# Mixture-of-experts steps: gate/up products in three parts, with the neighbouring step's turn and down products between them

## The diff under test

In TensorE's step s the gate/up products are cut into three parts, of 2, 2 and 4 slices. Between the first and the second stands the turn of the hidden row of step s - 1, which before stood at the end of step s - 1; between the second and the third stand `down(s - 1)` and `token_turn(s + 1)`. Step 0 does its gate/up products and the token turn of step 1 ahead of the plan of steps, and the last step's turn and down products follow behind the loop. The down weights of an expert are split in two halves rather than at once, the counts of their semaphores with them. ScalarE's and VectorE's steps take the new order: first what belongs to step s - 1 (hidden row's split, gate/up weights' splits, eviction), then the next step's tokens, then SiLU or the multiplication of step s, with the halves of the down split around it.

```diff
@@ scalar
-            def down_high(n):
-                buf = n % 2 if isinstance(n, int) else bass.ds(n % 2, 1)
-                act.wait_ge(dn_landed, n + 1)
-                act.activation(dn_hi[:, buf], dn_raw[:, buf], ACT.Copy).then_inc(dn_hi_made.sem, 1)
+            def down_high(n, k):
+                buf, part = (n % 2 if isinstance(n, int) else bass.ds(n % 2, 1)), slice(k * D, (k + 1) * D)
+                act.activation(dn_hi[:, buf, part], dn_raw[:, buf, part], ACT.Copy).then_inc(dn_hi_made.sem, 1)
...
             def step(s, r):
                 j = r % 2
-                plan = splits_of(act, s)
+                if not first(s):
+                    plan = splits_of(act, s - 1)
+                    hidden_high(s - 1)
+                    with act.If(plan % 2 > 0):
+                        n = plan // 4 + 2
+                        act.wait_ge(gu_landed, n + 1)
+                        for half in range(2):
+                            up_high(n, half)
+                    evict(s - 1, out[:, 1 - j, :])
+                tokens_high(s + 1, 1 - j)
+                if not first(s):
+                    with act.If(plan % 2 > 0):
+                        n = plan // 4 + 2
+                        act.wait_ge(dn_landed, n + 1)
+                        down_high(n, 0)
                 up_made.wait(act, s)
                 hid_made.wait(act, s - 1)
                 act.activation(silu, bank(psum, 2 + j)[:, 0:DE], ACT.Silu, scale=slot_wr[:, 1, bass.ds(s, 1)]).then_inc(silu_made.sem, 1)
-                tokens_high(s + 1, 1 - j)
-                with act.If(plan % 2 > 0):
-                    n = plan // 4 + 2
-                    act.wait_ge(gu_landed, n + 1)
-                    for half in range(2):
-                        up_high(n, half)
-                hidden_high(s)
                 if not first(s):
-                    evict(s - 1, out[:, 1 - j, :])
-                    with act.If(plan // 2 % 2 > 0):
-                        down_high(plan // 4 + 1)
+                    with act.If(plan % 2 > 0):
+                        down_high(plan // 4 + 2, 1)
 
             def last(used):
+                hidden_high(used - 1)
                 evict(used - 1, last_out)
@@ tensor
-            def up(s, j, n):
+            def up(s, j, n, k0, k1):
                 buf = bass.ds(n % 2, 1)
-                hid_made.wait(pe, s - 2)
-                for half in range(2):
-                    xT_hi_made.wait(pe, 2 * s + half)
-                    xT_lo_made.wait(pe, 2 * s + half)
-                    gu_hi_made.wait(pe, n * 2 + half)
-                    gu_lo_made.wait(pe, n * 2 + half)
-                    h = half * KH
-                    mm = product(pe, bank(psum, 2 + j), lambda k: (xT_hi[:, j, h + k, :], xT_lo[:, j, h + k, :]),
-                                 lambda k: (gu_hi[:, buf, h + k], gu_lo[:, buf, h + k]), KH, first=half == 0, last=half == 1)
-                mm.then_inc(up_made.sem, 1)
+                half = k0 // KH
+                if k0 == 0:
+                    hid_made.wait(pe, s - 2)
+                xT_hi_made.wait(pe, 2 * s + half)
+                xT_lo_made.wait(pe, 2 * s + half)
+                gu_hi_made.wait(pe, n * 2 + half)
+                gu_lo_made.wait(pe, n * 2 + half)
+                mm = product(pe, bank(psum, 2 + j), lambda k: (xT_hi[:, j, k0 + k, :], xT_lo[:, j, k0 + k, :]),
+                             lambda k: (gu_hi[:, buf, k0 + k], gu_lo[:, buf, k0 + k]), k1 - k0, first=k0 == 0, last=k1 == KD)
+                if k1 == KD:
+                    mm.then_inc(up_made.sem, 1)
...
-                dn_hi_made.wait(pe, n)
-                dn_lo_made.wait(pe, n)
+                dn_hi_made.wait(pe, n * 2 + 1)
+                dn_lo_made.wait(pe, n * 2 + 1)
...
             def step(s, r):
                 if not first(s):
                     pair = experts_of(pe, s)
-                    up(s, r % 2, pair // NE)
-                token_turn(s + 1, (r + 1) % RING)
-                if not first(s):
+                    up(s, r % 2, pair // NE, 0, KH // 2)
+                    hidden_turn(s - 1)
+                    up(s, r % 2, pair // NE, KH // 2, KH)
                     down(s - 1, pair % NE)
-                hidden_turn(s)
+                    token_turn(s + 1, (r + 1) % RING)
+                    up(s, r % 2, pair // NE, KH, KD)
+
+            def last_step(used):
+                hidden_turn(used - 1)
+                down(used - 1, experts_of(pe, used) % NE)
...
-            up(0, 0, 0)
+            up(0, 0, 0, 0, KH)
+            token_turn(1, 1)
+            up(0, 0, 0, KH, KD)
             pe.wait_ge(plan_made, 1)
-            over_steps(pe, step, lambda used: down(used - 1, experts_of(pe, used) % NE))
+            over_steps(pe, step, last_step)
@@ vector
             def step(s, r):
                 j = r % 2
-                plan = splits_of(dve, s)
+                if not first(s):
+                    plan = splits_of(dve, s - 1)
+                    hidden_low(s - 1)
+                    if isinstance(s, int) and s == 1:
+                        up_low(1, 1)
+                    with dve.If(plan // 2 % 2 > 0):
+                        down_low(plan // 4 + 1, 1)
+                    with dve.If(plan % 2 > 0):
+                        for half in range(2):
+                            up_low(plan // 4 + 2, half)
+                tokens_low(s + 1, 1 - j)
+                if first(s):
+                    for k in range(KF):
+                        down_low(0, k)
+                if isinstance(s, int) and s == 1:
+                    for k in range(KF):
+                        down_low(1, k)
                 silu_made.wait(dve, s)
                 hidT_made.wait(dve, s - 1)
                 dve.scalar_tensor_tensor(hid, silu, slot_wr[:, 0, bass.ds(s, 1)], bank(psum, 2 + j)[:, DE:], ALU.mult,
                                          ALU.mult).then_inc(hid_made.sem, 1)
-                tokens_low(s + 1, 1 - j)
-                if first(s):
-                    up_low(1, 1)
-                with dve.If(plan % 2 > 0):
-                    for half in range(2):
-                        up_low(plan // 4 + 2, half)
-                hidden_low(s)
-                if first(s):
-                    down_low(1)
-                else:
-                    with dve.If(plan // 2 % 2 > 0):
-                        down_low(plan // 4 + 1)
+                if not first(s):
+                    with dve.If(plan % 2 > 0):
+                        down_low(plan // 4 + 2, 0)
...
-            over_steps(dve, step, lambda used: None)
+            over_steps(dve, step, lambda used: hidden_low(used - 1))
```

More of the change, by code:

```diff
@@ L1729, in load_down @@
             def load_down(i):
-                dn_hi_made.wait(sp, i - 2)
-                dn_lo_made.wait(sp, i - 2)
+                dn_hi_made.wait(sp, 2 * i - 3)
+                dn_lo_made.wait(sp, 2 * i - 3)
                 sp.dma_start(dn_raw[:, i % 2], io["w_dn"][i], max_dma_last_dim=4 * D).then_inc(dn_in[i % 2], DMA)
@@ L1958, in _ @@
             act.wait_ge(evicted, 3 * KD)
-            down_high(0)
+            act.wait_ge(dn_landed, 1)
+            for k in range(KF):
+                down_high(0, k)
             act.wait_ge(e_shifted, 1)
             act.activation(ratio[:, :], ratio[:, :], ACT.Exp).then_inc(e_exped, 1)
-            down_high(1)
+            act.wait_ge(dn_landed, 2)
+            for k in range(KF):
+                down_high(1, k)
             tokens_high(0, 0)
@@ L2242, in over_last, with down_low @@
                 return a.unsqueeze(2).broadcast_to([P, a.shape[1], n])
[L2244 to L2247, removed]
+            def down_low(n, k):
+                buf, part = (n % 2 if isinstance(n, int) else bass.ds(n % 2, 1)), slice(k * D, (k + 1) * D)
+                dn_hi_made.wait(dve, n * 2 + k)
+                dve.tensor_tensor(dn_lo[:, buf, part], dn_raw[:, buf, part], dn_hi[:, buf, part].bitcast(F32),
+                                  ALU.subtract).then_inc(dn_lo_made.sem, 1)
             dve.wait_ge(squared, KD)
@@ L2375, in step @@
                                          ALU.mult).then_inc(hid_made.sem, 1)
-                tokens_low(s + 1, 1 - j)
-                if first(s):
-                    up_low(1, 1)
-                with dve.If(plan % 2 > 0):
-                    for half in range(2):
-                        up_low(plan // 4 + 2, half)
-                hidden_low(s)
-                if first(s):
-                    down_low(1)
-                else:
-                    with dve.If(plan // 2 % 2 > 0):
-                        down_low(plan // 4 + 1)
+                if not first(s):
+                    with dve.If(plan % 2 > 0):
+                        down_low(plan // 4 + 2, 0)
             dve.wait_ge(first_asked, 1)
-            down_low(0)
             up_low(1, 0)
             dve.wait_ge(slots_made, 1)
-            over_steps(dve, step, lambda used: None)
```

(1 more changed line is left out.)

## What the kernel has to compute

```python
def hier_moe(h, w_rg, b_rg, w_re, b_re, w_gate, w_up, w_down):
    """Top-1 expert group, then top-2 experts within it; gate = p(group) * renormalised p(expert)."""
    ...
    combine = jnp.sum(jax.nn.one_hot(eidx, N_EXPERTS, dtype=jnp.float32) * top_w[..., None], axis=1)
    a = jnp.einsum("nd,edf->nef", h, w_gate)
    bu = jnp.einsum("nd,edf->nef", h, w_up)
    hid = jax.nn.silu(a) * bu * combine[..., None].astype(h.dtype)
    return jnp.einsum("nef,efd->nd", hid, w_down)
```

## Where the time went without the edit

| what | before |
| --- | --- |
| time, median of 3 runs | 956.01 us (955.7 to 956.21) |
| profiled execution: time / span | 956.22 us / 954.3 us |
| granted TensorE clock, mean share | 0.982 |
| busy: PE / DVE / ACT / POOL | 95% / 48% / 37% / 24% |

### Profiler output for the unedited kernel

How to read it: one execution, slowest core, us unless ns; L and a number is a source line. 1 busy time by engine, 2 the same in 40 slices (tenths; PEclk the granted TensorE clock), 3 DMA queues, 4 the chain that set the end, 5 groups by cost and what they waited for, 6 DMA issues and landing times. The chain is left out here.

```text
span 954.3 us, 16252 instructions
## 1 busy us (share of the span) xinstructions
PE 910.1 (95%) x5417; PEld 820.8 (86%) x5418; DVE 460.3 (48%) x842; ACT 356.2 (37%) x614; POOL 225.8 (24%) x241
## 2 busy tenths in 40 slices
PE   7899999999899999999999999999899999999993
PEld 6677776787898999999999999999887888888882
DVE  5587876433222222222232245443887768587550
ACT  5656655200232112111121141221436667566551
POOL 2434322344220000000000020000043356354552
PEclk9799999999999999999999999999899999999997
DMA  7221320300201201101011016963438898989733
GB/s 243 91 84 50 100 69 6 88 1 1 102 1 67 68 33 53 46 33 66 33 37 62 22 66 196 321 227 110 147 126 286 288 321 281 325 243 341 239 53 45
DMA packets 59247, 118.57 MB, mean 124 GB/s; under 512 B 9357, under 2 KB 34637, under 8 KB 59184
## 3 DMA queue, kind: packets, MB, share of 16 engines
q1 hardware_dynamic: 50672, 100.10, 30.6%
q0 software_dynamic: 7488, 17.85, 8.2%
q10 hardware_dynamic: 1040, 0.00, 0.1%
HBM read 105.37 MB, written 23.00 MB: 135 GB/s over the span
## 5 line engine op out<-in xcount | busy, mean ns | idle before, releaser
L1411 ACT ACTIVATE gate<-psum 128x352 f32<-128x352 f32 x48 | 22.2, 464 | 209.9 <-PE psum L73 209.9
L71 PE MATMUL psum<-w_hi,hT_hi 128*128 128x512 f32 (+3 forms) x224 | 84.1, 376 | 4.7 <-DVE hT_lo L1037 2.0
L2183 DVE TENSOR_TENSOR hT_lo<-room,hT_hi (+1 forms) x32 | 72.1, 2290 | 16.5 <-ACT hT_hi L1880 16.5
L73 PE MATMUL psum<-w_hi,hT_lo 128*128 128x512 f32 (+3 forms) x224 | 80.1, 357 | 0.0
L72 PE MATMUL psum<-w_lo,hT_hi 128*128 128x512 f32 (+3 forms) x224 | 79.9, 357 | 0.0
L71 PE MATMUL psum<-hT_hi,x_xT_hi 128*128 (+1 forms) x192 | 77.6, 404 | 1.2 <-DVE x_xT_lo L2337 0.9
L71 PE MATMUL psum<-hT_hi,w_hi 128*128 128x352 f32 x240 | 77.5, 323 | 0.0
L72 PE MATMUL psum<-hT_lo,w_hi 128*128 128x352 f32 x240 | 77.0, 321 | 0.0
L73 PE MATMUL psum<-hT_hi,w_lo 128*128 128x352 f32 x240 | 77.0, 321 | 0.0
L72 PE MATMUL psum<-hT_lo,x_xT_hi 128*128 (+1 forms) x192 | 75.2, 392 | 0.0
L73 PE MATMUL psum<-hT_hi,x_xT_lo 128*128 (+1 forms) x192 | 75.2, 392 | 0.0
(11 more groups left out here) (347 smaller groups left out, 2326.7 us busy)
## 6 DMA issues: line engine op xcount, KB each, us to landing
room<-in_w_gu SPq DMA_DIRECT2D x16, 2048.0 KB, 11.8
dn_raw<-in_w_dn SPq DMA_DIRECT2D x16, 1024.0 KB, 7.1
g_w_raw<-in_w_ab SPq DMA_DIRECT2D x15, 768.0 KB, 4.3
xT_chunk<-in_xT SPq DMA_DIRECT2D x8, 528.0 KB, 3.8
x_in<-in_x SPq DMA_DIRECT2D x8, 512.0 KB, 3.7
out_y<-y SPq DMA_DIRECT2D x8, 512.0 KB, 3.2
hn_rows<-squares SPq DMA_DIRECT2D x8, 512.0 KB, 3.2
o_w_raw<-in_w_out_t SPq DMA_DIRECT2D x7, 512.0 KB, 6.7
```

The source lines that it names most:

```text
L71: eng.matmul(out, lh, rh, start=first and k == 0, stop=False)
L73: mm = eng.matmul(out, ll, rh, start=False, stop=last and k == nk - 1)
L1411: act.activation(gate[:, (ab + c) % 2, :], bank(psum, gate_pair(ab, c))[:, 0:TC], ACT.Sigmoid).then_inc(gated.sem, 1)
L2183: dve.tensor_tensor(gu_lo[:, buf, ks], gu_raw[:, buf, ks], gu_hi[:, buf, ks].bitcast(F32), ALU.subtract).then_inc(gu_lo_made.sem, 1)
```

## Forecast, written ahead of the run

TensorE was taken to pace the expert steps. Terms 5.5 (hidden turn) + 0.5 (first steps) - 2.1 (tail) + 1 (closer splits) = +4.9 us; forecast 960.5 us, between 954.5 and 965.5.

## Timing with the edit

Change in run time: +1.7%.

| what | before | after |
| --- | --- | --- |
| time, median | 955.86 us (954.84 to 956.21, 4 runs) | 973.29 us (971.93 to 974.15, 4 runs) |
| ratio, 95% interval | | 1.0172 (1.0154 to 1.019) |
| profiled execution: time / span | 956.22 / 954.3 us | 971.93 / 969.9 us |
| granted TensorE clock, mean share | 0.982 | 0.983 |
| busy: PE / DVE / ACT / POOL | 95% / 48% / 37% / 24% | 95% / 48% / 37% / 21% |

The change costs 17.4 us. TensorE is still shown as 95% busy. Intervals of 22 steps between hidden turns show where the time went: before, the turn at 726.76 and the one 22 steps later at 934.88 are 9.46 us a step; after, those at 716.79 and 941.32 are 10.21 us a step. That is 16.4 us, where the spans differ by 15.6 us; all that lies outside these intervals was 0.8 us shorter (954.3 - 208.1 = 746.2, 969.9 - 224.5 = 745.4).

A forecast was written before the change was run, and what follows sets the result against it.

The forecast's parts named there:

- the steps had nothing to win: TensorE in the 24 expert steps: it sets the pace with only a few single waits, so reordering gains nothing in steady steps.
- The turn of the hidden row: TensorE, each step: only six products hide SiLU and multiplication, so the turn waits; 22 steps x 0.25 us = 5.5 us lost.
- The turn's own two splits fit under the next six products: Between hidden turn and down products: splitting the turned hidden row is hidden by six TensorE products, so no loss was added.
- The halved down splits fit around the SiLU: Down-weight splits in each step: no loss of their own; 1 us added for splits closer to users in new-expert steps.
- The first steps and the tail: First steps: 0.9 us wait goes, down splits delay VectorE, +0.5 us; tail: last scatter goes out near 942.6, -2.1 us.
- The strongest way to the other side: Hidden row arrives in time, first steps gain 0.9 us, scatter 2 to 3 us: 952.5 us; faster overall had chance 0.13.

## Afterwards

### Why the prediction was wrong

The prediction was 960.5 us, between 954.5 and 965.5, slower with a chance of 0.65. The direction was right; the time, 973.29 us, lies outside the range, and the loss was 17.4 us where 4.9 us had been summed (which on 956.0 us gives 960.9, not 960.5).

**The main cause of the measured outcome** is the new order of work: TensorE, which paced the steps almost without a pause at 9.5 us each, now reaches three consumers before the other engines have made their inputs, and a step takes 10.2 us. By the distances between TensorE's instructions, 16 us of the loss are such gaps (18 us after, 2 us before): 9.7 us at the down products, 5.1 us around the hidden row's turn (2.2 us before, at the gate/up products that stood behind it), 3.3 us at the next gate/up products. Order alone gives most of it back: with three parts, halved down splits and all added waits kept, but the down products moved behind the third part, ScalarE's eviction and down splits behind the SiLU, and VectorE's token split put between the halves of an expert's weight split, the kernel took 959.31 us, a ratio to before of 1.003 (1.0013 to 1.0047) against 1.0172 for the change. That kernel's gaps are 4 us; without the gaps 22 steps take 206.9 us before, 207.3 us after the change and 207.6 us in it, so the three parts as such cost TensorE under 1 us.

**That the steps had nothing to win** held nearly: the gaps before were 2.2 us in 23 steps, and half of that stood in the first.

**The turn of the hidden row was to wait 0.25 us in each of 22 steps, 5.5 us.** Right in mechanism; that the size is near is partly luck. The turn waited in 13 of 23 steps and not in all. In the step read here the row was ready 0.06 us before the turn started (848.90, 848.96), and the turn was only 0.1 us late; but the product behind it came 0.34 us after it (849.30), against 0.13 us before the change:

```profile
821.63 0.38 PE L2066 MATMUL psum<-ident,y 128*128 128x128 f32 x2
...
821.76 0.48 PE L71 MATMUL psum<-hT_hi,x_xT_hi 128*128 x1
```

In all, the gaps around the turn are 5.1 us in 23 steps, 0.22 us each, 0.7 us of it a wait of the second turn behind the first steps' down splits. With 1.03 us of other work put ahead of the turn they are 0.

**"The turn's own two splits fit under the next six products": this step failed, and it is the largest term.** It was put at nothing, and the down products' gaps were 9.7 us. By bare durations it would have fitted: turn, ScalarE's copy and VectorE's subtraction are about 1.2 us, the six products 1.4 us. But from the turn's start to the first down product the first 23 steps took 1.79 us at the least and 2.71 us at the most. In the step read here it was 2.44 us (848.96 to 851.40): 0.44 + 0.38 + 0.42 us of work and 1.2 us of hand-overs. VectorE began 0.62 us after ScalarE had ended, since its queue held the load of the step's plan into registers ahead of that subtraction; with the load put behind it, it began 0.04 us after. TensorE began 0.55 us after VectorE had ended. VectorE's part is that large in six of the 23 steps only, and in ten it is under 0.05 us; TensorE's is 0.53 to 0.57 us in all of them. Before the change such a delay stood under other products and cost nothing. With 1.03 us of other work put ahead of the down products, their gaps fell from 9.7 us to none and the kernel to 966.44 us.

What fills TensorE's 0.55 us stands in the trace. Between VectorE's end (850.85) and the first weight load for the down products (851.39) the queue of weight loads runs four instructions one behind the other, at 850.90, 851.00, 851.14 and 851.25. The first three (line, queue, operation, count: shortest/median/longest in ns, first and last start):

```profile
L122 PEldq EVENT_SEMAPHORE  x2: 51/51/51, 850.9 to 851.1; - x2
L122 PEldq FUSED_REGOPS  x1: 78/78/78, 851.0 to 851.0; - x1
```

The four are the waits for the five things that the down products need; the one for VectorE's half comes first, and only when it is met do the others follow, though what they wait for was ready. The turn's wait for its row sits on its own weight load, which starts 0.05 us after the row. In the tail before the change the same products waited for the eviction, the last wait in their list, and started 0.21 us after its end at 936.59:

```profile
935.57 1.02 ACT L1932 ACTIVATE y<-psum 128x1024 f32<-128x1024 f32 x1
935.71 0.42 DVE L2366 TENSOR_TENSOR hT_lo<-psum,hT_hi 128x256 fp32r<-128x256 f32 x1 [1.75 <-ACT hT_hi L1927]
936.80 0.49 PE L71 MATMUL psum<-x_dn_hi,hT_hi 128*128 x1 [1.54 <-ACT y L1932]
...
938.30 0.40 PE L71 MATMUL psum<-x_dn_hi,hT_hi 128*128 x1
```

So with VectorE's half as the last wait the hand-over would be some 0.3 us shorter, an estimate from 0.55 and 0.21 us; no run tried it.

**"The halved down splits fit around the SiLU", with 1 us allowed for splits that come closer to their users.** That term was too small as well: the gaps ahead of the gate/up products alone were 3.3 us. What was missed is that VectorE, 48% busy over the span, has almost no free time in a step with a new expert. Its stretch of such a step before, and of one after (us; busy time of PE, PEld, DVE, ACT, POOL, then granted clock, DMA share, GB/s):

```profile
793.00:802.40 9.40, 9.40 (x48) 7.80 (x47) 8.71 (x7) 7.56 (x8) 3.85 (x5) 1.00 0.88 235
```

```profile
859.40:869.80 10.40, 10.33 (x50) 7.85 (x49) 9.31 (x9) 8.76 (x10) 3.67 (x5) 1.00 0.92 327
```

8.71 of 9.40 us, and 9.31 of 10.40. The old order put the tokens' split ahead of the 4.5 us of weight splits; the new one puts it behind them. On so full a queue three repairs of one wait made another. With the token turn put ahead of the hidden row's turn, the wait for the tokens' low part grew to 12.1 us and the time to 978.75 us. With the token split put earlier on VectorE instead, the wait for the hidden row grew to 9.3 us and the time to 977.04 us. With VectorE's plan load put behind its split of the hidden row, the gaps ahead of the gate/up products grew to 9.8 us and the time to 975.08 us.

**The first steps and the tail were put at +0.5 and -2.1 us**, together -1.6 us. They gave between -0.8 and +0.4 us, by which stretches are counted as the 22 steps. The last scatter, as predicted, no longer waited for the one before it: it started 0.9 us behind the last eviction, where it had been 3.7. But that eviction came later than the 1.2 us that were allowed. From the last gate/up product to the eviction's end it took 9.46 us (950.13 to 959.59); before, 10.03 us (930.97 to 941.00), with a token turn and one more group of down products in it, which took 3.7 us. That is 3.1 us more for the same work. 1.2 us of it are TensorE's clock. Its granted share after, in the stretches around the waits for the turn and for the down products (columns as above):

```profile
950.00:952.00 2.00, 0.64 (x4) 0.21 (x3) 0.48 (x1) 0.47 (x1) 0.64 (x2) 1.00 0.66 59
952.00:954.00 2.00, 0.32 (x2) 0.08 (x2) 0.42 (x1) 0.38 (x1) 0.00 (x0) 0.92 0.96 182
954.00:956.00 2.00, 1.86 (x4) 1.50 (x5) 0.00 (x0) 0.00 (x0) 0.00 (x0) 0.50 0.11 21
```

TensorE was busy for 0.64 us and then 0.32 us of 2 us each, and then had half its clock, 1.2 instead of 2.4 GHz: six products took 2.72 us (954.14 to 956.86), where the same six took 1.50 us before (936.80 to 938.30). The Trainium skill (TensorE: Matmul & The Clock Gate, What's actually happening) calls the low level the idle engine's default, which activity releases; the trace agrees, with 0.50 behind the two waits and 0.98 from 957 us on.

**The strongest way to the other side**, a hidden row in time and 952.5 us, did not happen: the row came in time in ten of 23 steps only, and the down products came late, by 0.04 to 0.91 us, in all of them.

### What to carry to other kernels

Where one engine paces a loop without a pause, price a new order by the full path of each hand-over, not by the durations in it: what stands ahead of the instruction in the producing queue (a register load, a branch, another split), and what the consumer's queue does between its wait and its first instruction. Here 1.2 us of work needed 1.8 to 2.7 us. Then count the busy time of the helping engines in the worst step and not over the span; one at 93% there, as VectorE was before the change, may serve one consumer earlier only by serving another later, as with the three moves above. And look for small gaps by start-to-start distances, since overlapping instructions hide them from the waits view.

### What the runs showed that was not expected

- The wait for a split costs TensorE 0.53 to 0.57 us from the producer's end to the first down product in every step (850.85 to 851.40, and 953.60 to 954.14 in the tail), since the waits for four more inputs run behind it, one after another; a wait at the turn costs 0.06 us.
- The first product after such a wait is followed only 0.33 us later (954.14 aside, at half clock; 851.40 to 851.73), 0.1 us more than the usual 0.23. Behind a turn this was so before the change too (828.16 to 828.47).
- The load of the step's plan into registers took 0.3 us in most steps and 0.96 to 1.22 us in five of 23. In the step read here, ahead of a VectorE instruction, it put that one's start 0.6 us back, with nothing to hide it.
- Behind two waits of 1.5 and 2.0 us close together, with only the short turn between them, TensorE had half its clock for 2.7 us.
